# Perceptrons of a two-block model: seven products of half tiles (Strassen's scheme) in place of eight

### What does this kernel compute?

```
def rms_norm_2(x, gain):
    xf = x.astype(jnp.float32)
    y = xf * lax.rsqrt(jnp.mean(xf * xf, axis=-1, keepdims=True) + EPS)
    return (y * gain.astype(jnp.float32)).astype(x.dtype)

def sqrelu_mlp(h, w_up, w_down):
    return jnp.square(jax.nn.relu(h @ w_up)) @ w_down
...
        h = h + sqrelu_mlp(rms_norm_2(h, ln_mlp[i]), mlp_w_up[i], mlp_w_down[i])
```

### What does the change do?

The first two tiles of each perceptron stay as they are. The other 62 are taken as 31 pairs. A pair is a 2 x 2 block matrix (halves of the contraction by two tiles), its operand a 2 x 2 block matrix as well (halves of the contraction by halves of the columns, 264 or 256 each). Seven products of half tiles, each with its three parts, replace eight. Four of the seven take sums of weights, which VectorE forms in f32 from the raw tiles; ScalarE and GpSimd then split the seven half tiles. Four take sums of operands, formed by VectorE and split by ScalarE and VectorE. Seven operations of VectorE combine the products into the four outputs, the first product being copied out of PSUM by ScalarE. The norm's scale is applied, squared, to the downward outputs before they are added to the residual. Slots of split weights are halves now (eight), and PSUM is a ring of eight banks.

```diff
-MLP = QUARTERS * 2 * KT
+MLP_TILES = QUARTERS * 2 * KT
+MLP_PAIRS = MLP_TILES // 2 - 1
+MLP = 2 + 7 * MLP_PAIRS
 U_DT = LAYERS1 * LAYER1
...
+def mlp_products(s):
+    return (1, 2, 4, 3, 6, 7, 5) if mlp_edge(s) else (1, 2, 3, 6, 7, 5, 4)
+WEIGHTS_OF = {1: (0, 0), 2: (0, 1), 3: (1, 1), 5: 0, 7: 1, 6: 2, 4: 3}
...
+    def source(self, u):
+        tile, part = UNIT[u][:2]
+        if tile is None:
+            return self.w_sum[part[1] % 4 // 2][:, part[1] % 2, :]
+        if part is None:
+            return self.w_raw[:, tile % 2, :]
+        return self.w_raw[:, tile % 2, 4 * P * part:4 * P * part + 4 * P]
+    def split(self, t, u):
+        slot = UNIT[u][2]
+        if UNIT[u][1] is None:
+            return t[:, slot // 2, :]
+        return t[:, slot // 2, 4 * P * (slot % 2):4 * P * (slot % 2) + 4 * P]
...
-            e.wait_ge(S["w_lo"], u - 1)
+            e.wait_ge(S["w_lo"], TILE_LOWS[u - 2])
+            if TILE_SUMS[u - 2]:
+                e.wait_ge(S["w_sum"], TILE_SUMS[u - 2])
...
-        e.tensor_tensor(g.w_lo[:, u % 4, :], g.w_raw[:, u % 2, :], g.w_hi[:, u % 4, :].bitcast(F32),
+        e.tensor_tensor(g.split(g.w_lo, u), g.source(u), g.split(g.w_hi, u).bitcast(F32),
...
+def pe_mlp_product(g, e, which, s, i, tiles=range(KT // 2)):
+    S = g.S
+    u = (U_MLP0, U_MLP1)[which] + 2 + 7 * s + i
+    qi, up, _ = mlp_pair(s)
+    product = mlp_products(s)[i]
+    n = 7 * s + i
+    bank = RING[n % 8]
+    if tiles[0] == 0:
+        e.wait_ge(S["w_lo"], u + 1)
+        if 2 <= n < 6:
+            e.wait_ge(S["plain"], 3 * which + 3)
+        elif 6 <= n < 8:
+            e.wait_ge(S["mean"], RS_NORM[(3, 5)[which]])
+        elif n >= 8:
+            before, j = divmod(n - 8, 7)
+            by = READ_BY[mlp_products(before)[j]]
+            if by:
+                e.wait_ge(S["combo"], COMBOS * (MLP_PAIRS * which + before) + by)
+            else:
+                e.wait_ge(S["evict"], MLP_PAIRS * which + before + 1)
+    slot = UNIT[u][2]
+    for k in tiles:
+        at = 4 * P * (slot % 2) + P * k
+        if mlp_edge(s):
+            if up:
+                e.wait_ge(S["s_lo"], 20 * which + k + 1)
+            elif product in (1, 2, 4):
+                e.wait_ge(S["op_lo"], 16 * which + 4 * qi + k + 1)
+            else:
+                e.wait_ge(S["s_lo"], hidden_set(which, qi, k) + 1)
+        x_hi, x_lo = pe_mlp_operand(g, which, s, product, k)
+        for j, (w, x) in enumerate(((g.w_hi, x_hi), (g.w_hi, x_lo), (g.w_lo, x_hi))):
+            mm = e.matmul(g.psum[:, bank, 0:mlp_width(which)], w[:, slot // 2, at:at + P], x,
+                          start=k == 0 and j == 0, stop=k == KT // 2 - 1 and j == 2)
+    if tiles[-1] == KT // 2 - 1:
+        mm.then_inc(S["unit"], 1)
...
+def pe_mlp(g, e, which):
+    S = g.S
+    units, norm = ((U_MLP0, 3), (U_MLP1, 5))[which]
+    e.wait_ge(S["add"], (ADD_SSD, ADD_MLA)[which] + KT - 2)
+    pe_units_behind_norm(g, e, norm, (units, units + 1), (0, 2))
+    pe_norm(g, e, norm)
+    for s in range(MLP_PAIRS):
+        if mlp_edge(s):
+            for group in (range(3), range(3, 7)):
+                for i in group:
+                    pe_mlp_product(g, e, which, s, i, range(KT // 2 - 1))
+                for i in group:
+                    pe_mlp_product(g, e, which, s, i, range(KT // 2 - 1, KT // 2))
...
+def act_op_high(g, e, which, qi, k):
+    c = hidden_set(which, qi, k)
+    w = mlp_width(which)
+    e.wait_ge(g.S["raw_a"], c + 1)
+    e.activation(g.op_hi[:, k, 0:3, 0:w], g.stage[:, 1:4, 0:w], ACT.Copy).then_inc(g.S["op_hi"], 1)
...
+def act_hidden_a(g, e, which, s):
+    S = g.S
+    qi, _, k = mlp_pair(s)
+    c, w = hidden_set(which, qi, k), mlp_width(which)
+    act_stage_free(g, e, c)
+    e.wait_ge(S["combo"], COMBOS * (MLP_PAIRS * which + s) + 6)
+    e.activation(g.stage[:, 1:4, 0:w], g.results[:, 0:3, 0:w], ACT.Relu).then_inc(S["relu"], 1)
+    e.wait_ge(S["relu"], relus(which, s) + 1)
+    e.activation(g.stage[:, 1:4, 0:w], g.stage[:, 1:4, 0:w], ACT.Square).then_inc(S["raw_a"], 1)
+    act_op_high(g, e, which, qi, k)
...
+def act_evict(g, e, which, s):
+    S = g.S
+    n = MLP_PAIRS * which + s
+    e.wait_ge(S["unit"], (U_MLP0, U_MLP1)[which] + 2 + 7 * s + 1)
+    if n:
+        e.wait_ge(S["combo"], COMBOS * (n - 1) + 2)
+    w = mlp_width(which)
+    e.activation(g.part2[:, 0, 0:w], g.psum[:, RING[7 * s % 8], 0:w], ACT.Copy).then_inc(S["evict"], 1)
...
+def dve_sums(g, e, which, c):
+    S = g.S
+    w = mlp_width(which)
+    a21, a11, a12, a22, s1, s2, s3, s4 = (g.stage[:, i, 0:w] for i in range(8))
+    e.wait_ge(S["raw_a"], c + 1)
+    e.wait_ge(S["raw_b"], c + 1)
+    if c:
+        e.wait_ge(S["s_lo"], c)
+    e.tensor_tensor(s1, a21, a22, ALU.add).then_inc(S["s_sum"], 1)
+    e.tensor_tensor(s3, a11, a21, ALU.subtract).then_inc(S["s_sum"], 1)
+    e.wait_ge(S["s_sum"], 4 * c + 1)
+    e.tensor_tensor(s2, s1, a11, ALU.subtract).then_inc(S["s_sum"], 1)
+    e.wait_ge(S["s_sum"], 4 * c + 3)
+    e.tensor_tensor(s4, a12, s2, ALU.subtract).then_inc(S["s_sum"], 1)
+def dve_sums_low(g, e, which, c, hi, lo):
+    S = g.S
+    w = mlp_width(which)
+    e.wait_ge(S["s_hi"], c + 1)
+    e.tensor_tensor(lo[:, :, 0:w], g.stage[:, 4:8, 0:w], hi[:, :, 0:w].bitcast(F32),
+                    ALU.subtract).then_inc(S["s_lo"], 1)
...
+def dve_weight_sums(g, e, which, s, which_ones):
+    S = g.S
+    n = MLP_PAIRS * which + s
+    tile = (W_MLP0, W_MLP1)[which] + 2 + 2 * s
+    b11, b21 = (g.w_raw[:, tile % 2, 4 * P * i:4 * P * i + 4 * P] for i in range(2))
+    b12, b22 = (g.w_raw[:, (tile + 1) % 2, 4 * P * i:4 * P * i + 4 * P] for i in range(2))
+    t1, t3, t2, t4 = (g.w_sum[i // 2][:, i % 2, :] for i in range(4))
+    first = (U_MLP0, U_MLP1)[which] + 2 + 7 * (s - 1)
+    for i in which_ones:
+        if i == 0:
+            for t in (tile, tile + 1):
+                e.wait_ge(S[f"load{t % 2}"], 16 * (t // 2 + 1))
+        if s:
+            at = [WEIGHTS_OF[product] for product in mlp_products(s - 1)].index(i)
+            e.wait_ge(S["w_lo"], first + at + 1)
+        if i == 2:
+            e.wait_ge(S["w_sum"], 4 * n + 1)
+        if i == 3:
+            e.wait_ge(S["w_sum"], 4 * n + 3)
+        out, a, b = ((t1, b12, b11), (t3, b22, b12), (t2, b22, t1), (t4, t2, b21))[i]
+        e.tensor_tensor(out, a, b, ALU.subtract).then_inc(S["w_sum"], 1)
...
+def dve_op_low(g, e, which, qi, k):
+    S = g.S
+    w = mlp_width(which)
+    e.wait_ge(S["op_hi"], 16 * which + 4 * qi + k + 1)
+    e.tensor_tensor(g.op_lo[:, k, 0:3, 0:w], g.stage[:, 1:4, 0:w], g.op_hi[:, k, 0:3, 0:w].bitcast(F32),
+                    ALU.subtract).then_inc(S["op_lo"], 1)
...
+    products = mlp_products(s)
+    product = (2, 6, 7, 5, 5, 3, 4)[n]
+    p1, u2, u3, u4 = (g.part2[:, i, 0:w] for i in range(4))
+    c11, c12, c22, c21 = (g.results[:, i, 0:w] for i in range(4))
...
+    out, a, op = ((c11, p1, ALU.add), (u2, p1, ALU.add), (u3, u2, ALU.add), (u4, u2, ALU.add),
+                  (c22, u3, ALU.add), (c12, u4, ALU.add), (c21, u3, ALU.subtract))[n]
+    bank = RING[(7 * s + products.index(product)) % 8]
+    e.tensor_tensor(out, a, g.psum[:, bank, 0:w], op).then_inc(S["combo"], 1)
...
+def dve_times(g, e, which, s, i):
+    S = g.S
+    w = mlp_width(which)
+    downs = 16 * which + 4 * mlp_pair(s)[0] + mlp_pair(s)[2]
+    t = g.results[:, 1:3, 0:w] if i == 0 else g.results[:, 0:4:3, 0:w]
+    e.wait_ge(S["combo"], COMBOS * (MLP_PAIRS * which + s) + 6 + i)
+    e.wait_ge(S["scale_sq"], which + 1)
+    both = slice(mlp_half(which, 0).start, mlp_half(which, 1).stop)
+    e.tensor_tensor(t, t, halves(g.scale_sq[:, both]), ALU.mult).then_inc(S["times"], 1)
...
+def dve_mlp_add(g, e, which, s):
+    S = g.S
+    qi, _, k = mlp_pair(s)
+    w = mlp_width(which)
+    both = slice(mlp_half(which, 0).start, mlp_half(which, 1).stop)
+    e.wait_ge(S["times"], 2 * (16 * which + 4 * qi + k) + 2)
+    for i, t in enumerate((g.results[:, 0:4:3, 0:w], g.results[:, 1:3, 0:w])):
+        r = halves(g.resid[:, 2 * k + i, both])
+        e.tensor_tensor(r, r, t, ALU.add).then_inc(S["add"], 1)
...
+def dve_mlp_pair(g, e, which, s):
+    qi, up, k = mlp_pair(s)
+    before = s == 0 or mlp_pair(s - 1)[1]
+    qb, _, kb = mlp_pair(s - 1) if s else (0, True, 0)
+    cb = hidden_set(which, qb, kb)
+    more = s + 1 < MLP_PAIRS
+    def low():
+        dve_sums_low(g, e, which, cb, g.op_hi[:, kb, 3:7, :], g.op_lo[:, kb, 3:7, :])
+    if mlp_edge(s) and before:
+        dve_op_low(g, e, which, qb, kb)
+        dve_sums(g, e, which, cb)
+        if more:
+            dve_weight_sums(g, e, which, s + 1, (0, 1))
+        low()
+        if more:
+            dve_weight_sums(g, e, which, s + 1, (2, 3))
+        dve_combine(g, e, which, s, 0)
+        for n in (1, 2, 3, 4, 5):
+            dve_combine(g, e, which, s, n)
+    else:
+        if more:
+            dve_weight_sums(g, e, which, s + 1, range(4))
+        dve_combine(g, e, which, s, 0)
+        if before:
```

(221 more changed lines are left out.)

79 lines of the change are left out of this document (73 added, 6 removed).

### What does the profiler show before the change?

How to read it: one execution, slowest core, us unless ns; L and a number is a source line. 1 busy time by engine, 2 the same in 40 slices (tenths; PEclk the granted TensorE clock), 3 DMA queues, 4 the chain that set the end, 5 groups by cost and what they waited for, 6 DMA issues and landing times.

```text
span 2768.2 us, 36003 instructions
## 1 busy us (share of the span) xinstructions
PE 2672.4 (97%) x15144; PEld 2272.1 (82%) x15144; DVE 1223.6 (44%) x1649; ACT 980.4 (35%) x1479; POOL 932.2 (34%) x381
## 2 busy tenths in 40 slices
PE   7999999899999997999999999999979999999999
PEld 5777778677777777999999999999956777778887
DVE  6444442354444318688777331121244555422111
ACT  4333333433333323444444332232333444333222
POOL 3343344243443431233323334443321000254443
PEclk9999999999999998999999999999987888999999
DMA  4233332233332331221211222323210000133332
GB/s 134 86 111 93 95 109 84 62 110 93 95 101 86 101 91 39 62 62 56 62 60 58 73 84 86 94 88 92 81 54 23 24 16 15 55 107 99 92 91 92
DMA packets 61328, 215.65 MB, mean 78 GB/s; under 512 B 8176, under 2 KB 8560, under 8 KB 61168
## 3 DMA queue, kind: packets, MB, share of 16 engines
q1 hardware_dynamic: 57248, 202.05, 24.3%
q10 hardware_dynamic: 3920, 11.31, 1.3%
HBM read 211.24 MB, written 2.10 MB: 77 GB/s over the span
## 4 chain that ended last, share of the span: by engine, by line
PE 91%; DVE 5%; ACT 2%; issue 1%; DMA 0%; POOL 0%; ACTq 0%; DVEq 0%
PE psum L360 75%; PE psum L454 1%; PE psum L464 1%; PE psum L647 1%; PE psum L909 1%; PE psum L970 1%; PE psum L936 1%; PE psum L650 1%; PE psum L913 1%; PE psum L972 1%; PE psum L934 1%; PE psum L372 1%; PE psum L953 1%; PE psum L602 1%; DVE sb_scale L1537 1%
## 5 line engine op out<-in xcount | busy, mean ns | idle before, releaser
L340 POOL TENSOR_TENSOR sb_w_lo<-sb_w_raw,sb_w_hi 128x1024 fp32r<-128x1024 f32 x377 | 932.0, 2475 | 1813.9 <-ACT sb_w_hi L1098 1813.7
L360 PE MATMUL psum<-sb_h_hi,sb_w_hi 128*128 128x512 f32 (+1 forms) x2648 | 824.1, 353 | 48.2 <-DVE sb_h_lo L1546 32.7
L360 PE MATMUL psum<-sb_h_lo,sb_w_hi 128*128 128x512 f32 (+1 forms) x2648 | 795.5, 342 | 0.0
L360 PE MATMUL psum<-sb_h_hi,sb_w_lo 128*128 128x512 f32 (+1 forms) x2648 | 791.9, 341 | 0.0
L1098 ACT ACTIVATE sb_w_hi<-sb_w_raw 128x1024 fp32r<-128x1024 f32 x377 | 395.5, 1054 | 602.7 <-PE psum L360 458.8
L360 PEld LDWEIGHTS psum<-sb_h_hi,sb_w_hi 128*128 128x128 f32 x2648 | 459.5, 190 | 123.8 <-issue 36.5
L360 PEld LDWEIGHTS psum<-sb_h_lo,sb_w_hi 128*128 128x128 f32 x2648 | 458.1, 190 | 62.9 <-issue 7.5
L360 PEld LDWEIGHTS psum<-sb_h_hi,sb_w_lo 128*128 128x128 f32 x2648 | 458.4, 190 | 56.6
L360 PE MATMUL psum<-sb_mix_hi,sb_w_hi 128*128 128x264 f32 (+1 forms) x1424 | 421.9, 342 | 10.2 <-POOL sb_w_lo L340 5.6
L360 PE MATMUL psum<-sb_mix_lo,sb_w_hi 128*128 128x264 f32 (+1 forms) x1424 | 414.0, 336 | 0.0
L360 PE MATMUL psum<-sb_mix_hi,sb_w_lo 128*128 128x264 f32 (+1 forms) x1424 | 412.4, 335 | 0.0
(11 more groups left out here) (275 smaller groups left out, 2637.7 us busy)
## 6 DMA issues: line engine op xcount, KB each, us to landing
sb_w_raw<-in_weights SPq DMA_DIRECT2D x377, 512.0 KB, 3.5
sb_decay<-in_decay ACTq DMA_DIRECT2D x16, 640.0 KB, 3.9
sb_resid<-in_x SPq DMA_DIRECT2D x4, 512.0 KB, 9.6
out<-sb_resid SPq DMA_DIRECT2D x8, 256.0 KB, 2.1
sb_table<-in_rope_table ACTq DMA_DIRECT2D x1, 264.0 KB, 3.4
sb_s<-in_positions ACTq DMA_DIRECT2D x1, 256.0 KB, 7.6
sb_cols<-in_cols ACTq DMA_DIRECT2D x1, 158.5 KB, 4.8
sb_ones<-in_ones ACTq DMA_DIRECT2D x1, 64.0 KB, 5.9
```

The source lines that it names most:

```text
L340: e.tensor_tensor(g.w_lo[:, u % 4, :], g.w_raw[:, u % 2, :], g.w_hi[:, u % 4, :].bitcast(F32), ALU.subtract).then_inc(S["w_lo"], 1)
L360: mm = e.matmul(g.psum[0:m, at + b, 0:wd], w[:, slot, P * i:P * i + m], xs[:, tile, c:c + wd], start=first and n == 0, stop=last and n == 2)
```

### How long did it take before?

| | before |
|---|---|
| median of three runs | 2783.66 us |
| profiled execution, own time | 2770.03 us |
| its span in the trace | 2768.2 us |
| TensorE (PE) busy | 2672.4 us, 97% |
| VectorE (DVE) busy | 1223.6 us, 44% |
| ScalarE (ACT) busy | 980.4 us, 35% |
| GpSimd (POOL) busy | 932.2 us, 34% |
| HBM traffic over the span | 77 GB/s |

### What was expected?

VectorE and GpSimd, excluding each other, were taken to bound the pairs: from 2784 us, +76 us as the floor of their added work and +80 us of waits, handovers and turns gave 2940 us, range 2855 to 3035.

### What happened to the run time?

The kernel now needs 6.5% more time.

The changed kernel took 2962.45 us (median of four runs, 2961.53 to 2963.89) against 2783.97 us: a ratio of 1.065, 95% interval 1.0626 to 1.0673. It is slower by about 178 us. Taken again beside the later runs, the kernel before took 2768.35 and 2767.04 us while kernels built on the change stayed where they were, so the slowdown lies between 178 and some 194 us. The profiled execution took 2961.53 us, its span is 2959.4 us.

A forecast was written before the change was run, and what follows sets the result against it.

The forecast's parts named there:

- the pace passes from TensorE to VectorE and GpSimd: In the perceptrons' pairs, VectorE and GpSimd work adds up to 12.7 us a pair, against 10.3 for TensorE.
- GpSimd's half split: GpSimd's splitting of half weight tiles: seven a pair at 1.13 us each, about 7.9 us.
- TensorE's saving: Matmul time saved in the pairs: 46 us in the first perceptron, 25 in the second; 71 us if TensorE still bound.
- the floor of the added work: GpSimd's and VectorE's work added for each pair, 12.7 us; over 62 pairs 787 us for 711, +76 us.
- 1.3 us for waits in program order, handovers and turns: Waits a pair, including eight turns from upward to downward tiles where the last hidden tile is awaited: +80 us more.
- VectorE's 0.54 us for an operation of 128x512: Time for each of VectorE's four weight sums in a pair; 2.2 us together.
- The other side: Both engines interleave without loss, the lock costs little at half tiles, TensorE stays the bound: about 2715 us; chance faster 0.10.

### Why was the prediction right?

The kernel was forecast to slow from about 2784 to 2940 us, 2855 to 3035; it took 2962.45 us.

**What bounds the stage.** The forecast was that the pace passes from TensorE to VectorE and GpSimd, which exclude each other where VectorE reads two operands from SBUF. That is the main cause of the outcome, and it was shown: with the second operand of every such operation in the pairs read from an idle PSUM bank full of zeros, at the same lengths, counts and order (so that sums, low parts and adds are left out), the kernel took 2774.44 us in place of 2959.08 us, both with seven PSUM banks in the ring. So the exclusion costs 184.6 us, and nearly all of the slowdown goes with it. With the weight sums alone changed so the kernel gained 112.0 us, with the other operations alone 79.1 us. In the changed kernel's trace, weight sums of 128x512 that take 0.69 us beside an idle GpSimd take 1.49 us on average, and GpSimd's half splits take 1.45 to 1.71 us where they take 1.30 with nothing to shut them out.

The Trainium skill, SBUF — State Buffer, section "Who interferes with whom", states that a VectorE instruction with two SBUF inputs contends with a GpSimd instruction that reads SBUF, that the contention is an exclusive lock, and that with at most one SBUF input (outside modes that use both ports) it does not contend. By that rule the trace agrees: before the change a sum of 0.68 us took 2.85 us beside a GpSimd split and ended 0.54 us after it, and weight sums with their second operand in PSUM took 0.68 us at the side of busy GpSimd.

**What TensorE's saving was worth.** The forecast put 71 us of TensorE time off the path. With another third of the pairs' matmuls left out, the changed kernel took 2960.77 us for 2962.45: the saving was worth next to nothing, as forecast. TensorE's granted clock in the first perceptron was 1.00 before, 0.90 after the change and 0.78 with the third left out; what the lower clock alone costs was not measured.

**The price of a pair.** The forecast had 12.7 us as the floor of the added work (seven half splits of GpSimd and VectorE's sums, multiplying and adding) and 1.3 us for waits in program order, handovers and turns, 14.0 us together. The trace shows 14.2 us as the mean of a quarter of eight pairs (113.7 us), and 470.1 and 445.1 us for the perceptrons with entry and exit. So the total came out near, but its two parts were off. The term that was mis-sized is GpSimd's half split: 1.13 us was forecast, half of a whole one, and it takes 1.25 us where nothing holds it up (four in 5.00 us), so seven are 8.8 us in place of 7.9. VectorE's 0.54 us for an operation of 128x512 held: a split and a sum in turn took 1.72 us (3.44 for two splits), about 0.5 more than the split alone. Added up as forecast, but with 1.25 us, a downward pair has 8.8 + 8 x 0.54 = 13.1 us, and it took 12.9 to 13.0, so hardly any wait is left there. An upward pair has 8.8 + 2.2 + 3.0 = 14.0 us by the same sum and took 15.99 us in two steps of a quarter and 11.75 in a third. There the work closes to a ring: operand sums, ScalarE's rounding and split, four of GpSimd's splits, the weight sums that wait for them, and the operand sums behind those. Without the exclusion this ring still takes 12.31 us, against 10.3 us of TensorE. That a too small split and a flat 1.3 us of waits gave nearly the right mean is in part luck.

**What was not forecast.** The attention stage between the perceptrons grew by 8.1 us, 411.9 to 420.0 us; operand sums for the second perceptron now stand in it, but that they are the cause was only read from the program. The stage also varies by itself: at a granted clock of 0.83 it took 411.9 us before, 420.0 after and 418.9 with seven PSUM banks, and in other executions, at 0.78 to 0.79, 439.8 to 447.9 us.

**The other side.** The forecast's way to a gain, 2715 us, was that the lock costs little and TensorE stays the bound. Even with the lock taken out by construction the kernel took 2774.44 us, level with the kernel before (2768.35 us, ratio 1.0043, 1.001 to 1.0075): that way had further steps that it left out. The ring of 12.31 us in the upward pairs is one; the turns between upward and downward pairs and the entry of each perceptron hold the rest, and were not taken apart.

### What carries over to other kernels?

Before work is moved from a full engine to ones that are half idle, look at which of them share something: what VectorE does with two SBUF operands and what GpSimd does have to be added for each step, not laid side by side, and the sum set against the engine that is relieved. Count for each operation what it adds while the two take turns (here about 0.5 us for 128x512), not its whole length in a profile (0.68 us). A row of the old profile in which an operation takes four times its usual length beside the other engine is enough to suspect it. Where sums, splits and multiplications of one step wait for each other through three engines, time also the ring from one step to the next; it can be longer than the work of any engine.
